# A state-space mixer's output projection: the first 64 products placed singly

### Which function is being tuned?

```python
def sconv_ssd_mixer(x, w_in, sc_conv_w, ssm_conv_w, ssm_conv_b, dt_bias, a_log, d_skip, norm_g, w_out):
    h = x @ w_in
    sc_b, sc_c, sc_h, z, xbc, dt_raw = _split(h, [SC_WIDTH, SC_WIDTH, SC_WIDTH, SSM_INNER, SSM_XBC, SSM_HEADS])
    y_a = sc_b * causal_dwconv(sc_c * sc_h, sc_conv_w)
    xbc = jax.nn.silu(causal_dwconv(xbc, ssm_conv_w, ssm_conv_b))
    xs, bm, cm = _split(xbc, [SSM_INNER, SSM_GROUPS * SSM_STATE, SSM_GROUPS * SSM_STATE])
    ...
    y = ssd_chunked(xs, dt, a, bm.reshape(bsz, l, SSM_GROUPS, SSM_STATE), cm.reshape(bsz, l, SSM_GROUPS, SSM_STATE))
    y = y + d_skip.astype(jnp.float32)[:, None] * xs.astype(jnp.float32)
    y_b = gated_rmsnorm(y.reshape(bsz, l, SSM_INNER).astype(x.dtype), z, norm_g)
    return jnp.concatenate([y_a, y_b], axis=-1) @ w_out
```

### Which lines change?

`sout_first` now takes a number of products instead of a tile and goes on where the last call ended. Two products stand ahead of `btok`, one behind each `xtok` tile of the chunks 1 to 3 (six in all), 8, 7, 7, 7, 7, 7, 4 and 5 ahead of the pairs 0 to 7, and 4 behind the last pair: 64 as before, in the same order among themselves.

```diff
-            def sout_first(n):
-
-                t = T0["sout"] + n
-                if n < 4:
-                    st_tile_free(pe, "s_in", n)
-                else:
-                    m_read(pe, t - 4)
-                for k in range(C8):
+            first_done = [0]
+
+            def sout_first(count):
+
+
+                for at in range(first_done[0], first_done[0] + count):
+                    n, k = at // C8, at % C8
+                    t = T0["sout"] + n
+                    if k == 0 and n < 4:
+                        st_tile_free(pe, "s_in", n)
+                    elif k == 0:
+                        m_read(pe, t - 4)
                     mm = pe.matmul(mbank(t)[:, :], weights(1), YY[:, k], start=(k == 0), stop=(n < 4 and k == C8 - 1))
                     signal(mm, m_full if n < 4 and k == C8 - 1 else None)
+                first_done[0] += count
+
+
+            BETWEEN = (8, 7, 7, 7, 7, 7, 4, 5, 4)
...
             tr.then_inc(a_full, 1)
-            sout_first(0)
+            sout_first(2)
             pe.wait_ge(xbc_done, 12)
...
                     for j in range(4):
                         tr = pe.transpose(abank(t)[:, j * P:(j + 1) * P], XBC[:, 4 * g + j, c * P:(c + 1) * P], ident)
                     tr.then_inc(a_full, 1)
+                    if c:
+                        sout_first(1)
...
                     decays(j + 1)
                     if j == 6:
                         stats("grms0")
-                    sout_first(j + 1)
+                sout_first(BETWEEN[j])
                 t = pair_tile(j)
...
                 mm.then_inc(a_full, 1)
+            sout_first(BETWEEN[C8])
+            assert first_done[0] == 8 * C8
             sout_more(0, 0)
```

### Where does the old version spend its time?

The page is one execution under the profiler, slowest core; times in us unless marked ns, Lnnn a source line. Parts: engine busy times, 40 slices in busy tenths (PEclk is TensorE's granted clock), DMA queues, the critical chain, the costliest instruction groups (busy, mean ns, idle before and its releaser), DMA issues.

```text
span 2608.6 us, 30355 instructions
## 1 busy us (share of the span) xinstructions
PE 2541.1 (97%) x10240; PEld 1815.7 (70%) x10240; DVE 1293.8 (50%) x2387; ACT 586.2 (22%) x1298; POOL 81.4 (3%) x117
## 2 busy tenths in 40 slices
PE   7999999999999999999998999999999999999998
PEld 5446776684444457888745888888844558888887
DVE  6666444351111136646275777753410656777633
ACT  3135112130000003222232322210221533222112
POOL 0001000000000010000020000000000100000000
PEclk9999999999999999999999999999999999999999
DMA  3224222238999952222112222223322012222233
GB/s 140 73 73 170 81 81 81 87 132 305 362 334 336 334 203 69 89 81 89 65 49 73 91 87 88 89 88 131 113 73 73 17 45 101 89 83 87 88 118 124
DMA packets 90379, 318.96 MB, mean 122 GB/s; under 512 B 9584, under 2 KB 13680, under 8 KB 90256
## 3 DMA queue, kind: packets, MB, share of 16 engines
q1 hardware_dynamic: 81408, 284.37, 31.7%
q10 hardware_dynamic: 5152, 19.92, 1.9%
q0 software_dynamic: 3728, 13.44, 1.5%
HBM read 295.61 MB, written 22.02 MB: 122 GB/s over the span
## 4 chain that ended last, share of the span: by engine, by line
PE 94%; DVE 3%; issue 1%; ACT 1%; DMA 1%; ACTq 0%; DVEq 0%; POOL 0%; POOLq 0%
PE bank L901 37%; PE bank L595 20%; PE bank L1050 13%; PE bank L718 3%; PE bank L965 3%; PE bank L872 3%; PE bank L1178 2%; PE bank L740 2%; PE bank L1187 1%; PE bank L767 1%; PE bank L1308 1%; PE bank L1320 1%; PE bank L750 1%; PE bank L629 1%; PE bank L1062 1%
## 5 line engine op out<-in xcount | busy, mean ns | idle before, releaser
L901 PE MATMUL bank<-SQ,arena 128*128 128x256 f32 x1728 | 396.6, 379 | 0.0
L901 PEld LDWEIGHTS bank<-SQ,arena 128*128 128x128 f32 x1728 | 328.2, 190 | 44.8 <-DVE arena L1955 0.2
L1050 PE MATMUL bank<-arena 128*128 128x512 f32 x768 | 332.7, 592 | 3.0 <-ACT arena L1637 1.9
L595 PE MATMUL bank<-arena,ring 128*128 128x256 f32 (+1 forms) x1280 | 319.7, 411 | 2.6 <-DVEq L2385 1.6
L595 PEld LDWEIGHTS bank<-arena,ring 128*128 128x128 f32 x1280 | 243.0, 190 | 78.6 <-issue 48.2
L901 PE MATMUL bank<-X,ring 128*128 128x256 f32 x1152 | 273.0, 379 | 1.1 <-ACT R L1444 1.1
L1050 PEld LDWEIGHTS bank<-arena 128*128 128x128 f32 x768 | 144.5, 190 | 178.5 <-issue 178.5
L901 PEld LDWEIGHTS bank<-X,ring 128*128 128x128 f32 x1152 | 218.7, 190 | 36.5 <-issue 7.4
L595 PE MATMUL bank<-X,ring 128*128 128x512 f32 x464 | 200.1, 592 | 0.0
L595 PEld LDWEIGHTS bank<-X,ring 128*128 128x128 f32 x464 | 88.0, 190 | 110.4 <-issue 110.4
L1977 DVE TENSOR_TENSOR bank<-bank,arena 128x256 f32<-128x256 f32 x84 | 36.3, 432 | 207.8 <-ACT bank L1570 207.5
(11 more groups left out here) (366 smaller groups left out, 3091.3 us busy)
## 6 DMA issues: line engine op xcount, KB each, us to landing
ring<-w_stream SPq DMA_DIRECT2D x338, 512.0 KB, 3.3
arena<-w_stream SPq DMA_DIRECT2D x192, 512.0 KB, 5.5
y_slots<-X ACTq DMA_DIRECT2D x1, 9216.0 KB, 26.2
y_slots<-arena ACTq DMA_DIRECT2D x16, 512.0 KB, 6.9
X<-x_t SPq DMA_DIRECT2D x2, 1024.0 KB, 7.4
x_tok<-arena ACTq DMA_DIRECT2D x1, 2048.0 KB, 8.5
out_t<-X SPq DMA_DIRECT2D x16, 128.0 KB, 2.2
part<-params SPq DMA_DIRECT2D x1, 824.0 KB, 10.6
```

The source lines that it names most:

```text
L595: mm = pe.matmul(mbank(t)[:, 0:width], w, r, start=(k == 0), stop=(k == len(rhs) - 1))
L901: mm = pe.matmul(out, w(n), v(k), start=start and n == 0, stop=n == len(chunk_pairs(p)) - 1, skip_group_check=not start)
L1050: mm = pe.matmul(bank[t % 4][:, :], w_, ERING[:, at:at + S], start=(k == 0), stop=(k == len(lhs) - 1))
```

### How long did it take before?

| | before |
|---|---|
| median of 3 runs | 2618.52 us (2614.99 to 2620.21) |
| profiled execution: its own time | 2610.4 us |
| its span in the trace | 2608.6 us |
| TensorE matmul busy | 2541.1 us, 97% of the span |
| VectorE busy | 1293.8 us, 50% |
| ScalarE busy | 586.2 us, 22% |
| chain of work that ended last | TensorE 94%, VectorE 3% |
| granted TensorE clock, mean | 0.995 |
| `sout_first` products (L1178) | 128 matmuls, from 1274.8 to 1367.6 us |

### Did it help?

Change in run time: -0.43%.

The changed kernel takes 2605.68 us (median of 5 runs, 2604.85 to 2606.18) against 2618.52 us of the kernel before (5 runs, 2610.40 to 2620.21): a ratio of 0.9957, with a 95% interval of 0.9940 to 0.9973, or 12.8 us at the medians. The profiled execution of the changed kernel took 2606.02 us.

A forecast was written before the change was run, and what follows sets the result against it. TensorE was taken to bound the kernel, except where the mixer leaves it idle. Gains of 2.2 + 4.5 + 1.7 + 2.8 = 11.2 us on its chain went with a forecast of 2607.5 us, 2602 to 2613 in 8 of 10 cases.

The forecast's parts named there:

- Products take the place of waits: In the mixer: the change adds and removes no matmul; it moves products into TensorE's three kinds of waits.
- the sum of 11.2 us: Whole forecast gain, all on TensorE's chain: 2.2 transposes, 4.5 and 1.7 waits around the last pair, 2.8 clock.
- nothing behind that would wait instead: Behind TensorE's chain: the forecast saw no other work that would wait once the 11.2 us were gone.
- The transposes, forecast 2.2 us: At four transposed tiles: TensorE's 0.54 us waits for VectorE to empty a bank go, 2.2 us together.
- 4.5 + 1.7 us of waits: Last pair: five products cut the 5.57 us wait ahead to about 1; four cover the 1.70 us behind.
- 1.4 + 1.4 of clock: After the long wait: the low clock costs about 1.4 us on the last pair, 1.4 on eight products behind.
- list of separate gains: Mixer: waits at transposes, ahead of and behind the last pair, and clock, priced one by one and added: 11.2 us.
- The way to the other side: Head loop: VectorE's 9.24 us round lags TensorE's 8.9, every pair waits, clock falls: about 2624 us; unlikely, slower given 0.03.
- The reason given: Head pairs: why waiting in every pair was held unlikely; a late VectorE collides less with GpSimd, no size given.

### Why was the prediction right, and where it was not?

**The main cause.** The changed kernel takes 2605.68 us, 12.8 us less at the medians, inside the range of 2602 to 2613 us and 1.8 us below the forecast of 2607.5, because products that need nothing from the other engines were moved under VectorE's work. The larger share lies at the last of the eight head pairs: from the end of the pair before it (pair 6) to the first normed product, the first with the normed half of `y_b`, VectorE and at the end ScalarE work for 10.5 us, and TensorE had nothing to do in them but the last pair, 1.7 us at full clock. The 10.5 us stayed the same when TensorE's wait there was filled with unused products. Nine useful products of 0.88 us were put there. With the head loop changed alone, the stretch from the transposes to the second norm's sums fell from 114.86 to 106.14 us and the kernel to 0.9968 of its time; with the products among the transposes alone, the stretch fell to 111.09 us and the kernel to 0.9986. With both, it is 102.41.

**Products take the place of waits; the sum of 11.2 us.** The mechanism was right: the stretch that holds the change got 12.45 us shorter. Two terms were off, in opposite directions. The forecast saw nothing behind that would wait instead; there is one such wait, 0.24 us ahead of the first norm's sums, for squares that ScalarE finishes late. Behind the stretch 1.7 us were lost in the profiled executions, at a low clock in a later attention, and it stays open whether that belongs to the change.

**The transposes, forecast 2.2 us.** This is the step that was mis-sized: 3.73 us were measured. The forecast took four waits of TensorE for an emptied bank, 0.54 us each, from rows of matmuls. Two more waits lay inside merged rows, and each of the four is 0.78 us long by the weight loads, since a matmul's modelled end covers the beginning of a wait. The six waits of the weight loads add up to 3.7 us, and with this part alone the stretch got 3.77 us shorter.

**The last pair, forecast 4.5 + 1.7 us of waits ahead of it and behind it and 1.4 + 1.4 of clock on it and on the products behind: 9.0 us.** Measured were 7.19 us to the first normed product and 1.53 in the first eight of them, 8.7 together. The wait ahead of the pair was forecast to shrink from 5.57 to about 1 us and came out as 1.09, the clock stayed up over it, and the wait behind the pair went. The forecast's list of separate gains, however, was not how the time hangs together. With five unused products put into the long wait of the kernel before, the pair ran at full clock, and the time to the first normed product did not move (83.51 us against 83.50): the pair's faster matmuls only lengthened the wait behind them, from 1.70 to 3.21 us. The low clock cost 1.5 us there, on the normed products, not 2.8: in that run the whole stretch got 1.45 us shorter. That the list came out right in the changed kernel is because there the four products behind the pair cover the norm, so that no wait could grow.

**The way to the other side: with seven products a pair's round on TensorE takes 8.9 us, and VectorE might be too slow for that, so that every pair waits.** It did not happen: TensorE waits for VectorE's matrices in none of the pairs 0 to 6; the last of them were ready 1.2 us or more ahead of each of the pairs 1 to 6. The forecast took VectorE's round as 9.24 us; the rounds of the changed kernel, from one finish of a pair to the next, are 8.69 and 8.93 us in these lines of its VectorE timeline:

```profile
1320.41 0.74 DVE L2763 SCALAR_TENSOR_TENSOR arena<-arena,part,bank 128x512 f32<-128x512 f32 x1
...
1329.10 0.74 DVE L2763 SCALAR_TENSOR_TENSOR arena<-arena,part,bank 128x512 f32<-128x512 f32 x1
1329.88 1.68 DVE L2766 TENSOR_TENSOR arena<-arena 128x512 f32<-128x512 f32 x1
1331.48 0.68 DVE L2787 TENSOR_TENSOR R<-R,arena 128x512 f32<-128x512 f32 x1
...
1338.03 0.74 DVE L2763 SCALAR_TENSOR_TENSOR arena<-arena,part,bank 128x512 f32<-128x512 f32 x1
```

The reason given, that a late VectorE collides less with GpSimd, shows in these rounds; in the three later ones VectorE is not late, and the same multiplication takes 1.75 to 1.76 us as before. GpSimd works for 2.6 us from 1328.40 on, at the end of the pair. In the kernel before, the first multiplication of the matrices took 1.75 us beside GpSimd's (1329.20 to 1330.95, GpSimd at work from 1327.46 to 1330.40); now VectorE comes to it later, and it takes 0.68, while only the operation before it is stretched (1.68 against 1.17). The Trainium skill, "GPSIMD Engine Reference", section 1, states that GpSimd shares its memory interfaces with VectorE and that instructions of VectorE with two inputs in SBUF contend for them; both stretched operations are of that form, and the trace agrees.

### What carries over to other kernels?

Where an engine waits for a chain on another engine, measure the chain from its start to its last release before pricing the waits in it: what can be gained is the useful work that fits beside the chain, and speeding up what stands inside it only moves the wait. Independent work is best saved for the longest such chain and given out in pieces no larger than each step needs; here five earlier pairs went without waiting on seven products instead of eight and pair 6 on four, which freed nine products for the last one. And read a wait of TensorE at its weight loads, with forms and rows kept apart, since of 3.7 us the rows of matmuls showed 2.2: merged rows hid 0.6 and the modelled ends 1.0.

### What did the runs show of the hardware?

In these traces, one of each kernel, the length of a wait did not decide whether the clock fell behind it. In the kernel with one whole tile moved from pair 6 to the last pair, 2.06 us of waiting were followed by a granted clock of 0.67 over the next 3.9 us (the third number from the end of its row of busy time by stretch), although the engine had worked through 7.1 us at full clock just before the last pair; in the kernel before with five unused products in its long wait, 3.21 us of waiting behind the last pair were followed by full clock. In the kernel before it fell within the wait of 5.57 us (0.80 over it) and stood at 0.50 through the pair. What tells the first two apart wasn't tried.

```profile
1375.10:1379.00 3.90, 3.88 (x6) 1.68 (x7) 2.18 (x4) 3.64 (x7) 0.00 (x0) 0.67 0.37 133
```
